# RMSNorm statistics of two transposed x tiles: four pair sums in place of eight squares

**Profiler page.** How to read it: one execution, slowest core, us unless ns; L and a number is a source line. 1 busy time by engine, 2 the same in 40 slices (tenths; PEclk the granted TensorE clock), 3 DMA queues, 4 the chain that set the end, 5 groups by cost and what they waited for, 6 DMA issues and landing times.

```text
span 1309.4 us, 18733 instructions; the slowest of 8 cores (1305.4 to 1309.4 us)
## 1 busy us (share of the span) xinstructions
PE 1282.9 (98%) x6734; PEld 651.5 (50%) x6816; DVE 523.4 (40%) x694; ACT 418.6 (32%) x870; POOL 94.6 (7%) x185
## 2 busy tenths in 40 slices
PE   8999999999999999999999999999999999999996
PEld 6566654455545666654444444444444444444442
DVE  3322223347697222222357321124467821212247
ACT  3311112344456111111168111123344811111137
POOL 2100000001001100000001100000010020000000
PEclk9999999999999999999999999999999999999998
DMA  9999322129625973231189996321396299333123
GB/s 214 173 213 216 66 49 49 29 42 179 117 48 90 178 130 65 49 65 33 28 176 257 219 200 113 62 49 25 76 170 117 57 159 171 65 66 56 33 41 129
DMA packets 88474, 139.89 MB, mean 107 GB/s; under 512 B 58304, under 2 KB 58560, under 8 KB 87872
## 3 DMA queue, kind: packets, MB, share of 16 engines
q0 software_dynamic: 25296, 90.25, 41.5%
q1 hardware_dynamic: 63088, 48.43, 13.7%
HBM read 206.03 MB, written 9.51 MB: 165 GB/s over the span
## 4 chain that ended last, share of the span: by engine, by line
PE 91%; ACT 3%; DVE 2%; issue 2%; DMA 2%; SPq 0%; ACTq 0%; DVEq 0%
PE ps L214 59%; PE ps L559 27%; PE ps L548 3%; DMA h<-xT 1%; PE ps L862 1%; ACT L219 1%; DVE big L223 1%; DVE big L227 1%; DVE nT L223 1%; PE ps L711 1%; ACT sg L219 1%; PE ps L502 0%; DMA nT<-nbr 0%; ACT big L219 0%; PE ps L807 0%
## 5 line engine op out<-in xcount | busy, mean ns | idle before, releaser
L214 PE MATMUL ps<-nT,ring 128*128 128x384 bf16 (+1 forms) x4127 | 768.7, 347 | 3.6 <-DMA nT<-nbr 1.1
L214 PEld LDWEIGHTS ps<-nT,ring 128*128 128x128 bf16 x4160 | 407.1, 98 | 361.1 <-issue 5.1
L227 DVE TENSOR_TENSOR big<-ps,sg 128x384 bf16<-128x384 f32 (+1 forms) x220 | 133.7, 610 | 464.7 <-PE ps L214 457.8
L559 PE MATMUL ps<-ring,big 128*128 128x512 bf16 x1291 | 283.7, 379 | 1.5
L219 ACT ACTIVATE sg<-ps 128x384 f32<-128x384 f32 (+1 forms) x237 | 126.5, 537 | 481.2 <-PE ps L214 477.5
L559 PEld LDWEIGHTS ps<-ring,big 128*128 128x128 bf16 x1320 | 129.2, 98 | 155.5
L255 POOL DMA_DIRECT2D ring<-w x170 | 90.2, 539 | 1043.6 <-PE ps L214 410.4
L219 ACT ACTIVATE big<-ps 128x1024 bf16<-128x1024 f32 (+4 forms) x89 | 75.3, 862 | 224.0 <-PE ps L559 192.9
L227 DVE TENSOR_TENSOR zsc<-ps,gains 128x1024 f32<-128x1024 f32 x51 | 62.3, 1222 | 180.6 <-ACT big L219 180.5
L559 PE MATMUL ps<-ring,nT 128*128 128x512 bf16 x470 | 104.7, 379 | 0.9 <-issue 0.4
L559 PEld LDWEIGHTS ps<-ring,nT 128*128 128x128 bf16 x480 | 46.8, 98 | 57.1 <-issue 1.3
(11 more groups left out here) (78 smaller groups left out, 366.4 us busy)
## 6 DMA issues: line engine op xcount, KB each, us to landing
ring<-w POOLq DMA_DIRECT2D x170, 512.0 KB, 15.0
h<-x SPq DMA_DIRECT2D x17, 512.0 KB, 36.9
gains<-gain SPq DMA_DIRECT2D x12, 512.0 KB, 11.2
y<-big SPq DMA_DIRECT2D x12, 512.0 KB, 11.5
big<-xT SPq DMA_DIRECT2D x2, 2048.0 KB, 14.5
h<-xT SPq DMA_DIRECT2D x2, 1536.0 KB, 13.1
y<-zsc SPq DMA_DIRECT2D x4, 512.0 KB, 6.7
h<-xT SPq DMA_DIRECT2D x2, 768.0 KB, 7.6
```

The lines of the kernel that those rows point to most:

```text
L214: ins = nc.tensor.matmul(out_ap, l, r, start=(i == 0), stop=(i == n - 1))
L227: return DVE.mark(nc.vector.tensor_tensor(out=out, in0=in0, in1=in1, op=op))
L559: ins = nc.tensor.matmul(o.t, lhs(k), sv, start=(k == 0), stop=(k == nk - 1))
```

**Old kernel.**

| | before |
|---|---|
| median of 3 runs | 1310.12 us (1309.73 to 1310.42) |
| profiled execution: its time | 1310.42 us |
| profiled execution: its span, slowest core | 1309.4 us |
| granted TensorE clock, all cores | 0.995 to 0.997 |
| TensorE matmul busy | 1282.9 us (98%) |
| VectorE busy | 523.4 us (40%) |
| ScalarE busy | 418.6 us (32%) |
| TensorE on the chain that ended last | 91% |

**Reference program.**

```python
def rmsnorm(x, g):
    xf = x.astype(jnp.float32)
    y = xf * lax.rsqrt(jnp.mean(xf * xf, axis=-1, keepdims=True) + EPS)
    return (y * g.astype(jnp.float32)).astype(x.dtype)

h = x + 0.5 * rmsnorm(swiglu(rmsnorm(x, ffn1_pre_g), w_gate, w_up, w_down), ffn1_post_g)
...  # conv and chunk mixer, output projection, second FFN
h = h + rmsnorm(sigmoid(h @ ple_w_gate) * (p_emb @ ple_w_proj), ple_post_g)
```

**Change tried.** For the two tiles, ScalarE writes the squares as float32 into the two halves of the scratch buffer `zsc`, two groups in each instruction, and VectorE adds the two groups of an instruction into one bfloat16 group. TensorE sums four groups in place of eight. The third and fourth squares wait for the first and second sum, because they write to the same half. In the second pass squares and sums also wait for `zfree`, the two stores that read `zsc` last. The other x tiles are left as they were.

```diff
--- before.py
+++ after.py
@@ -491,15 +491,26 @@
                 sq.append(act([xt_ev[P.idx, ti][i // 2], wait], out=o, in_=X[:, i:i + 2, :], func=AF.Square))
         return sq
 
-    def x_stat(P, ti, sq, dst=None):
+    def x_pair_sums(P, ti, wait):
+        c0, w = P.tiles[ti]
+        X = XT[P.idx, ti].rearrange("p (k s) -> p k s", k=8)
+        out = []
+        for i in range(0, 8, 2):
+            t = zsc_t[:, (i // 2) % 2, 0:2 * w].rearrange("p (k s) -> p k s", k=2)
+            e = act([xt_ev[P.idx, ti][i // 2], wait, out[-2:][:1] if i >= 4 else None], out=t, in_=X[:, i:i + 2, :],
+                    func=AF.Square)
+            out.append(tt([e, wait], nT_t[:, i // 2, c0:c0 + w], t[:, 0, :], t[:, 1, :], ALU.add))
+        return out
+
+    def x_stat(P, ti, sq, dst=None, n=8):
         c0, w = P.tiles[ti]
         bank = get_bank()
         sqt = x_sq_at(P, ti)
         PE.wait(ev_ones)
         ins = None
-        for k in range(8):
-            PE.wait(sq[k // 2])
-            ins = nc.tensor.matmul(bank.t[:, 0:w], ones_t[:], sqt[:, k, :], start=(k == 0), stop=(k == 7))
+        for k in range(n):
+            PE.wait(sq[k * len(sq) // n])
+            ins = nc.tensor.matmul(bank.t[:, 0:w], ones_t[:], sqt[:, k, :], start=(k == 0), stop=(k == n - 1))
         ev = xstat_ev[P.idx, ti] = PE.mark(ins)
         if dst is None:
             e1 = act([ev], out=bank.t[:, 0:w], in_=bank.t[:, 0:w], func=AF.Ln, bias=EPS, scale=0.5)
@@ -1029,10 +1040,10 @@
     nx = {}
 
     def start_square():
-        nx["sq"] = x_square(PASSES[0], 2)
+        nx["sq"] = x_pair_sums(PASSES[0], 2, None)
 
     def start_mid():
-        x_apply(PASSES[0], 2, *x_stat(PASSES[0], 2, nx["sq"]))
+        x_apply(PASSES[0], 2, *x_stat(PASSES[0], 2, nx["sq"], None, 4))
 
     def start_loads():
         SP.wait(fill_ev[3], xn_ev[0, 2][-1])
@@ -1045,10 +1056,10 @@
         gain_load(2)
 
     def next_square():
-        nx["sq"] = x_square(PASSES[1], 1)
+        nx["sq"] = x_pair_sums(PASSES[1], 1, [zfree])
 
     def next_mid():
-        e = x_apply(PASSES[1], 1, *x_stat(PASSES[1], 1, nx["sq"]))
+        e = x_apply(PASSES[1], 1, *x_stat(PASSES[1], 1, nx["sq"], None, 4))
         SP.wait(e)
         for b in range(PASSES[1].nb):
             x_load(PASSES[1], b, [h_free[b]])
```

**After the run.** About level: a run takes 0.41% more time than it did.

The change made the kernel slower: 1316.10 us median against 1309.82 us for the kernel before, measured beside it; ratio 1.0041, 95% interval 1.0030 to 1.0052, so about 5.4 us (0.0041 x 1309.8); the medians lie 6.3 us apart. Some executions, two of the seven of the changed kernel here and a few of either kernel in the experiments, ran with a lower clock on a whole die; the ratios leave them out, the medians do not.

A forecast was written before the change was run, and what follows sets the result against it. The prediction took TensorE, busy 98% of the span, to bound the kernel. Minus 0.65 us in the first pass plus 1.15 us in the second gave plus 0.5 us: 1310.6 us, range 1309.0 to 1312.2.

The forecast's parts named there:

- first place: Third x tile of the first pass, about 42 us: four of eight statistics matmuls removed, 0.65 us gained.
- the second: Second x tile of the second pass, about 710 us: TensorE loses 1.15 us where it was to gain 0.86.
- TensorE bounds the kernel, and only what holds it in its own order counts: Whole kernel: TensorE is busy 98% of the span, so only what it computes or waits for in order counts.
- Second place, the squares start when they used to: Second pass, second x tile: third square follows addition one (714.10 us), ending at 715.1; no wait for stores is priced.
- Second place, 1.15 us lost to the additions and the two buffers: Second pass, second x tile: late additions and shared buffers end the last statistics matmul near 717.05 instead of 715.89 us.
- VectorE's two products: Second pass: two SwiGLU products queued on VectorE ahead of the additions, ending at 713.46 us.
- No term for the clock: Whole kernel: the sum holds only minus 0.65 and plus 1.15 us, with nothing for a slower clock.
- The way to a slower end that was named: Second place: later squares delay Silu and products until banks or normalization hold TensorE 2 us or more; 1313 us; slower 0.07.
- The way to a faster end: Second place: additions slip ahead of the waiting products, both savings hold, 1308.6 us; faster by over 0.2% 0.03.

**Why the prediction was wrong.**

The prediction added up 0.65 us gained in the first place and 1.15 us lost in the second, half a microsecond slower in all; the kernel became about 5.4 us slower. The main cause of the slowdown is a wait that the prediction left out: in the second pass the float32 squares go to `zsc`, which the last stores of the first pass still read, and so they wait (`zfree`) until these stores have landed. With scratch that no store reads, the changed kernel's ratio to the kernel before fell from 1.0041 (1.0030 to 1.0052) to 1.0018 (1.0008 to 1.0029), so about 3.0 of the 5.4 us; and the kernel before became 3.8 us slower (ratio 1.0029, 1.0018 to 1.0039) with this wait and nothing else added to its squares.

**TensorE bounds the kernel, and only what holds it in its own order counts: right.** ScalarE and VectorE did hardly more work (VectorE 528.2 us busy in place of 523.4); what counted was when the statistics matmuls could run.

**First place, 0.65 us gained: right.** With the third tile alone changed, four matmuls held TensorE for 0.65 us in place of 1.30, and the kernel took 1309.03 us beside 1310.77 us (ratio 0.9990, 0.9981 to 1.0000: the gain, if any, is at the edge of what can be measured).

**Second place, the squares start when they used to: wrong, and this step decided.** The prediction let the third square wait for the first addition alone, as though the first two had begun on time. It took no account of `zfree`, a wait that it put at nothing without a reason. On the slowest core the last store of `zsc` was issued at 699.5 us and landed 14.8 us later; ScalarE sat 5.03 us for it, and TensorE came to the next unit of gate and up matmuls 20.22 us after the row of 64 such matmuls ahead of the statistics had begun, instead of 15.54 us. The trace of before would have told. The profile page lists these stores, four of both passes, at a median of 6.7 us to landing. The timeline and the DMA view of the kernel before, core 4 (the DMA view from 695 to 716 us: count of issues, size of each, median us to landing), show the two that matter and the squares:

```profile
694.88 3.21 SPq L870 DMA_DIRECT2D y<-zsc  x2
...
707.47 3.89 ACT L219 ACTIVATE nT<-big 128x1024 bf16<-128x1024 f32 x4
```

```profile
ring<-w POOLq DMA_DIRECT2D x6, 512.0 KB, 23.9
y<-zsc SPq DMA_DIRECT2D x2, 512.0 KB, 15.0
```

The second store was issued at 697.8 us; with 15.0 us it lands near 712.8 us, over 5 us after the squares of that core began. The slowest core of the kernel before, core 6, shows less of it:

```profile
y<-zsc SPq DMA_DIRECT2D x2, 512.0 KB, 11.5
```

There a store issued at 700.3 us lands near 711.8 us, and the squares began at 710.03 us. So one core's rows were not enough to see the size of the wait. The Trainium skill, page "DMA: Bandwidth & Descriptors", section "Issuing engines are not separate DMA queues", says that transfers from all issuing engines run on the same 16 DMA engines and interleave; this trace agrees, with stores from SyncE's queue and weight loads from GpSimd's in flight together and the DMA engines full (share 0.96 to 1.06 on core 4, in windows of 5 and 6 us from 695 to 716 us). Which transfers hold the stores up was not tested: the weight loads of core 4 were issued from 704.4 us on, over 6 us behind the second store, and the engines were full before that too.

**Second place, 1.15 us lost to the additions and the two buffers: right in mechanism, and near in size on TensorE.** The forecast had the additions start behind VectorE's two products and the third square wait for the first addition, with four matmuls fewer on the other side. With the squares in scratch that no store reads, every core came to the next unit 1.42 us later than before the change. With four buffers in place of two, and the additions still behind the two products, 0.33 us was left; so 1.09 us is the third square waiting for the first addition, and what follows from that. The 0.33 us is what TensorE loses to the late additions, about 1.2 us, less the 0.86 us of the four matmuls.

**No term for the clock: wrong.** The prediction priced gaps of TensorE by their length. With the squares in scratch that no store reads, the same short gaps ahead of the statistics matmuls (0.22, 0.97 and 0.57 us on core 3) brought the clock to 0.50 of full speed (1.2 of 2.4 GHz) on three of eight cores, and the rest of the span took about 1.7 us longer there. In the changed kernel it fell on all four cores whose squares waited longest for a store. The slowest core sets the time, so one such core is enough. This fits a net cost of 2.4 us for the additions and the two buffers (ratio 1.0018) in place of the 0.8 us that 1.42 less 0.65 gives. The Trainium skill, page "TensorE: Matmul & The Clock Gate", Part 1, says that the clock gate follows how busy TensorE has been recently; the changed kernel's rows agree, with 0.50 on core 4 behind 3 us without a matmul. What decided between the three cores and the other five, with the time from the row of 64 matmuls to the next unit alike to 0.01 us, no run here shows.

**The way to a slower end that was named, banks or the normalization holding TensorE for 2 us more: not it.** TensorE was held at the statistics matmuls themselves; the longest single gap on core 4, 2.97 us, is ahead of the first of them. The way to a faster end, the additions slipping ahead of the products, was not seen either: they ran behind them in every trace.

Taken together: about 3.0 us for the stores, with the clock that falls behind them; about 2.2 us for the two buffers (from ratio 1.0018 to 1.0001), of which 1.1 us is the gap and the rest is within the 1.7 us that the clock took on three cores; and the remainder, late additions less savings, is nothing that can be measured (ratio with four buffers 1.0001, 0.9990 to 1.0011). Each ratio is uncertain by 0.0010 either way, so these shares are rough. The split between gap and clock is read from the traces of one execution each.

**What to carry to other kernels.**

A scratch buffer taken from another stage brings that stage's last reader along; where the reader is a store, look up when the store lands in that very stretch, on every core, not its median over the kernel, and compare it with the start of the first write. If two engines hand tiles to each other through two buffers and the reader starts with a backlog, the writer stalls on it: use as many buffers as there are tiles in the burst, from memory that is dead there. And a gap of a few microseconds on TensorE isn't paid by its length alone: read the granted clock in the windows behind it, on all cores.

**What the runs showed that was not expected.**

The time from the start of the row of 64 matmuls ahead of the second pass's statistics to the unit behind them is 15.54 us in the kernel before. With the change and its scratch moved away from the stores, it was 16.95 to 16.96 us on all eight cores, and yet the clock fell behind it on three of them and stayed at 1.00 on five. In the kernel before with the stores' wait added the clock fell there only on the core where this time was longest (19.52 us), and not on one with 18.26 us. So whether gaps of this size cost the clock isn't settled by their size alone; with eight cores and the slowest counting, three cores of eight are enough.

In the changed kernel's profile the wait for the store delayed TensorE on exactly one core of each pair (0, 2, 4, 6). In the kernel before with the wait added the longer time of each pair was on cores 0, 2, 5 and 7, so it isn't always the same one. Why the cores of a pair differ was not tested.
